# Weight columns of neighbouring projections fetched together, in a ring of pieces of different sizes

## The chip, the cores and the metric

The kernel runs on the 8 cores of one Trainium2 chip. Every core reads all weights from HBM and computes the output for 32 of the 256 tokens. The metric is the device time of the slowest core in microseconds.

## What is computed

One decoder layer on x (256 x 1024, float32). Three mixers work side by side on the normalized tokens, and are merged by gates.

```python
xn = rms_norm(x, norm_gain)
proj = xn @ w_in                      # 1024 x 11840, split in 12
(gla_q, gla_k, gla_v, gla_lr, gla_gate, nsa_q, nsa_kv, nsa_g, nsa_gate,
 mem_q, mem_gate, merge) = jnp.split(proj, [int(c) for c in np.cumsum(SPLITS)[:-1]], axis=-1)
...
y_a = rms_norm(o, gla_out_norm).reshape(B, S, -1) * jax.nn.silu(gla_gate)   # o: chunked linear attention
y_b = o * jax.nn.silu(nsa_gate)       # o: compressed, selected and window attention
y_m = o.reshape(B, S, -1) * jax.nn.silu(mem_gate)   # o: attention to 256 memory tokens
z = jnp.einsum('bscw,cwd->bscd', jnp.stack([y_a, y_b, y_m], axis=2), w_branch)
g = jax.nn.sigmoid(merge.reshape(B, S, N_BRANCH, D_MODEL))
return x + jnp.sum(g * z, axis=2) @ w_out
```

In `w_in` the columns of some projections are neighbours: `nsa_q` and `nsa_kv`, `nsa_kv` and `nsa_g` and `nsa_gate`, `mem_q` and `mem_gate`, and the three parts of `merge`. The other weights are `w_mem_kv` (1024 x 2048), `w_branch` (3 x 1024 x 1024), `w_out` (1024 x 1024) and two of 2048 x 256 for the compression.

## The kernel before

The work is cut into jobs, one for each block of weight columns (`JOB`, from L58): `mga`, `mgb`, `mgm` are the three parts of merge, `gqk`, `gv`, `gg` belong to the linear attention, `nq`, `kv0`, `kv1`, `kv2`, `ng` to the sparse attention, `mq`, `mg`, `mk0`, `mk1`, `mv` to the memory attention, `cmp0`, `cmp1` to the compression, and `za`, `zb`, `zm`, `out` are the last products. A job comes in 4 or 8 pieces of 512 to 536 KB. A piece of most jobs is 128 rows of 1024 columns, that is 4 KB in each partition. A piece of a kv or mk job is 2 blocks of 512 columns (2 rows of 2 KB in each partition), one of a cmp job 4 blocks of 256 (4 rows of 1 KB).

`STREAM` is an order written by hand, in which the 148 pieces are fetched and used (`mga*2 kv0*2 ...`). SP issues them in this order, each by one DMA into one of 15 slots of `raw`. From the sixteenth on it first waits until the piece that had the slot has been read (`raw_used`): `piece_done` counts pieces read by TensorE, `lo_done` blocks split by VectorE.

A job is own or wide, and gqk is both. An own job multiplies the weights with the core's 32 tokens (`own_part`, L702, four column groups beside each other; two recorded matmuls for each written one). It accumulates in one of two PSUM banks; the next but one own job takes the bank again, and first waits (`own_bank_free`) for the copy by ScalarE, or, where the old job is nq, for `q_square` and `q_rope`. A wide job (kv, mk, gqk) multiplies with all 256 tokens at more than bfloat16's precision: ScalarE rounds the weights (`hi`, L1021), VectorE takes the rest (`lo`, L1250), and TensorE makes three products for each of them (L653 to L655 for kv, L660 to L663 otherwise). Wide jobs share one pair of banks, and the next one waits in `wide_banks_free` for `kv_square` and `kv_rope` of the last. A rope step needs, besides, that POOL has finished the item two before it.

Around the pieces every engine has a list of steps in `ORDER`, also by hand, in which `*n` stands for the next n pieces. On SP these are small inputs between the pieces: `x.0`, `x.1` (the tokens), `rope`, `mask`, `sums`, `gla` (nine DMAs: the second compression weights in rows of 256 B, and small tables) and `mem`, the memory tokens, which take the place of temporaries of the rope steps:

```python
            def memory():

                sp.wait_ge(kv_rope_done.sem, kv_rope_done.all())
                sp.wait_ge(q_rope_done.sem, q_rope_done.of())
                sp.dma_start(memx[:, :, :], io["mem"][0].rearrange("(t p) n -> p t n", p=P)).then_inc(mem_in, 16)
```

On TensorE they are transposes of x (`xt_turn`), of keys and queries (`k_turn`, `q_turn`), `alpha` and `decay` of the linear attention, `s`, `p_turn`, `pv` of the window and selected attention, `att` and `own_att` of the linear one, `cs` and `kc`, `vc` of the compressed one, `mt_turn`, `ms`, `mp_turn` of the memory one, `mixed` (products with the attention weights that gv and mv need) and `fold`, which brings an own job's result into shape.

Of the kernel before, what the change touches and what calls it, by code (L numbers as in the profile page):

```python
# [99 lines left out]
RAW_SLOTS, SPLIT_SLOTS, STAGES = 15, 3, 2  # L100
SPLIT = [(tick, d) for tick, (job, _) in enumerate(TICKS) if job in WIDE for d in range(JOB[job][3])]

# [8 lines left out]
        decay.3 k_turn.2.1 *1 s.0 s.1 *1 s.2 p_turn.0 *2 s.3 pv.0 p_turn.1 p_turn.2 *4 pv.1 *5 pv.2 fold.gqk *1
        p_turn.3 *2 cmp_fold.0 *2 own_att.0 kc *2 own_att.1 *2 cs att *5 mixed.a.1 *1 cmp_fold.1 *2 fold.ng cs_turn
        mixed.a.0 *1 vc *1 mt_turn.0 o_cmp *1 pv.3 mt_turn.1 *1 mt_turn.3 *3 mt_turn.2 *3 yb_turn *7 fold.mq *5
        fold.mgb *7 mk_sum ms *5 mp_turn mixed.m.0 *2 mixed.m.1 fold.gv *2 fold.mgm *6 fold.mg *7 fold.mv *10
        fold.za *9 fold.zb *1 fold.zm *8 fold.out
""",
    "act": """
        x_stat.0 x_stat.1 hi xt_hi.2 xt_hi.3 xt_hi.1 hi xt_hi.0 hi hi hi hi hi hi sincos kv_square.0.1
        kv_square.0.0 hi kv_rstd.0.0 hi hi vc_turned.1 own_copy.mga hi vc_turned.0 kv_rstd.0.1 hi lr_out hi
        gate_exp.mga hi hi kv_square.1.0 kv_square.1.1 own_copy.gg kv_rstd.1.0 hi gate_exp.gg k_turned.1.0  # L120
        kv_rstd.1.1 hi hi hi k_turned.1.1 hi hi q_square hi alpha_log.1 hi alpha_log.0 kv_square.2.0 kv_rstd.2.0
        kv_square.2.1 hi decay_exp.0 decay_exp.1 q_rstd k_turned.2.0 decay_exp.2 kv_rstd.2.1 q_turned decay_exp.3
        k_turned.2.1 s_exp.0 hi hi s_exp.1 hi own_copy.cmp0 s_exp.2 s_exp.3 hi mem_square.0 hi hi hi own_copy.gqk
        gq_out cmp_gelu.0 own_copy.cmp1 cs_exp gates_exp own_copy.ng mem_square.1 mem_rstd cmp_gelu.1 gate_exp.ng hi mt_hi.0
        mt_hi.3 own_copy.mgb own_copy.mq mt_hi.1 mt_hi.2 hi hi hi hi hi hi hi hi hi mk_square.0 hi hi
        hi hi hi own_copy.mgm gate_exp.mgb hi mk_square.1 mk_rstd ms_exp own_copy.gv own_copy.mg own_copy.mv
        gate_exp.mg own_copy.za gate_exp.mgm own_copy.zb own_copy.zm own_copy.out
# [1566 lines left out]
```

## Time and profile before

| | |
|---|---|
| median of 3 runs | 281.19 us (280.41 to 283.75) |
| the profiled execution | 281.44 us |
| its span on the slowest core, core 6 | 279.6 us |
| spans of the 8 cores | 273.6 to 279.6 us |
| TensorE matmuls busy | 227.4 us, 81% of the span |
| main DMA queue | 81.44 MB in 30,467 packets, 92.2% of the 16 engines' span |
| read from HBM | 81.29 MB, 291 GB/s over the span |

The span runs from the first to the last instruction of a core, and the time of the execution is a little longer. The DMA share is the time that packets took, over 16 engines; a share near 1 means that the queue always had packets. Each digit of the page's slices stands for 7 us.

### The profile page before, as it was taken

To read this page: it belongs to the slowest core of one execution; us is meant where nothing else is said; L and a number is where in the kernel's file an instruction comes from. 1 tells how busy PE (TensorE), PEld (TensorE's weight loads), DVE (VectorE), ACT (ScalarE), POOL (GpSimd) and SP (SyncE) were. 2 spreads that over 40 slices of the span, in tenths; PEclk is the share of its full clock that TensorE was granted. 3 is DMA by queue.
4 is the path that set the end of the run, shared out by engine and by line. 5 is a ranking of instruction groups with operands and counts; after the bars stand their busy time and mean duration, and the time that the engine had idled before them with its cause. 6 is when DMAs were issued, how large, how long until landed. Compare 5 with 4: busy or idle time off the path is not lost.

```text
span 279.6 us, 4776 instructions; the slowest of 8 cores (273.6 to 279.6 us)
## 1 busy us (share of the span) xinstructions
PE 227.4 (81%) x1941; PEld 139.8 (50%) x1941; DVE 86.7 (31%) x177; ACT 90.6 (32%) x208; POOL 34.9 (12%) x51
## 2 busy tenths in 40 slices
PE   1089969787999999999989877979958877675863
PEld 0057736452666557786776445867826531110120
DVE  1365233165336215331330465542230201000020
ACT  3463644237047344500251464332350002200100
POOL 4000450374101480001300000000000000000000
PEclk9999999997599999999998999999995995555556
DMA  6989999979999399999999999999999999999960
GB/s 175 272 262 332 317 351 276 326 223 367 262 314 333 97 278 311 313 293 316 291 322 332 282 334 259 354 310 309 326 271 332 309 311 336 346 335 345 318 226 27
DMA packets 30488, 81.73 MB, mean 292 GB/s; under 512 B 4491, under 2 KB 9442, under 8 KB 30467
## 3 DMA queue, kind: packets, MB, share of 16 engines
q1 hardware_dynamic: 30467, 81.44, 92.2%
q8 instruction: 15, 0.25, 0.3%
q14 instruction: 6, 0.05, 0.1%
HBM read 81.29 MB, written 0.13 MB: 291 GB/s over the span
## 4 chain that ended last, share of the span: by engine, by line
PE 53%; DMA 32%; DVE 5%; ACT 5%; issue 2%; POOL 1%; SPq 1%; ACTq 0%; POOLq 0%; DVEq 0%
DMA raw<-in_w_branch 11%; PE ps L702 11%; DMA raw<-in_w_out 7%; DMA raw<-in_w_in 6%; PE ps L660 5%; DMA raw<-in_w_mem_kv 4%; PE ps L662 4%; PE ps L663 4%; PE ps L653 4%; PE ps L655 3%; PE ps L654 3%; PE ps L584 3%; DMA xtok<-in_x 3%; PE ps L690 3%; PE ps L950 2%
## 5 line engine op out<-in xcount | busy, mean ns | idle before, releaser
L1250 DVE TENSOR_TENSOR wlo<-raw,whi 128x512 fp32r<-128x512 f32 x48 | 35.1, 740 | 41.9 <-ACT whi L1021 41.9
L702 PE MATMUL ps<-raw,xon 128*32 128x256 f32 x576 | 45.6, 417 | 2.4 <-ACT stage L980 2.4
L1021 ACT CAST whi<-raw 128x512 fp32r<-128x512 f32 x48 | 29.1, 619 | 47.9 <-PE ps L663 18.0
L660 PE MATMUL ps<-xth,whi 128*128 128x256 f32 x96 | 28.5, 297 | 3.1 <-issue 1.6
L662 PE MATMUL ps<-xtl,whi 128*128 128x256 f32 x96 | 27.1, 282 | 0.0
L663 PE MATMUL ps<-xth,wlo 128*128 128x256 f32 x96 | 27.1, 282 | 0.0
L653 PE MATMUL ps<-whi,xth 128*128 128x512 f32 x48 | 21.0, 437 | 5.7 <-DVE wlo L1250 4.6
L702 PEld LDWEIGHTS ps<-raw,xon 128*32 128x32 f32 x576 | 15.8, 115 | 18.0 <-issue 9.3
L1014 ACT COPY stage<-ps 128x256 f32<-128x256 f32 x13 | 4.9, 375 | 61.3 <-PE ps L702 61.3
L660 PEld LDWEIGHTS ps<-xth,whi 128*128 128x128 f32 x96 | 18.3, 190 | 8.7 <-issue 8.3
L655 PE MATMUL ps<-whi,xtl 128*128 128x512 f32 x48 | 19.8, 412 | 0.0
L654 PE MATMUL ps<-wlo,xth 128*128 128x512 f32 x48 | 19.7, 410 | 0.0
L662 PEld LDWEIGHTS ps<-xtl,whi 128*128 128x128 f32 x96 | 18.3, 191 | 0.0
L663 PEld LDWEIGHTS ps<-xth,wlo 128*128 128x128 f32 x96 | 18.3, 191 | 0.0
L653 PEld LDWEIGHTS ps<-whi,xth 128*128 128x128 f32 x48 | 9.5, 198 | 13.2 <-issue 5.4
L979 ACT ACT_TABLE_LOAD x6 | 7.7, 1283 | 14.9 <-PE ps L817 9.8
L1558 POOL TENSOR_TENSOR share_b<-share_c,vect 64x480 f32<-64x480 f32 x8 | 11.4, 1429 | 6.3 <-DVE share_c L1244 5.8
L702 PE MATMUL ps<-raw,branch_m 128*32 128x256 f32 x64 | 8.7, 634 | 4.3 <-DMA raw<-in_w_branch 4.3
L702 PE MATMUL ps<-raw,branch_b 128*32 128x256 f32 x64 | 8.6, 634 | 3.3 <-DMA raw<-in_w_branch 3.3
L655 PEld LDWEIGHTS ps<-whi,xtl 128*128 128x128 f32 x48 | 9.6, 199 | 2.3
L654 PEld LDWEIGHTS ps<-wlo,xth 128*128 128x128 f32 x48 | 9.6, 200 | 1.7
L584 PE MATMUL ps<-ident,xtok 128*128 128x128 f32 x16 | 3.9, 426 | 7.4 <-DVE xtok L1468 7.4
(226 smaller groups left out, 307.5 us busy)
## 6 DMA issues: line engine op xcount, KB each, us to landing
raw<-in_w_in SPq DMA_DIRECT2D x76, 512.0 KB, 12.5
raw<-in_w_branch SPq DMA_DIRECT2D x24, 512.0 KB, 16.5
raw<-in_w_mem_kv SPq DMA_DIRECT2D x16, 512.0 KB, 14.5
raw<-in_w_in SPq DMA_DIRECT2D x8, 536.0 KB, 13.5
raw<-in_w_in SPq DMA_DIRECT2D x8, 520.0 KB, 13.3
raw<-in_w_out SPq DMA_DIRECT2D x8, 512.0 KB, 19.8
raw<-in_w_cmp_k SPq DMA_DIRECT2D x4, 512.0 KB, 13.9
raw<-in_w_cmp_v SPq DMA_DIRECT2D x4, 512.0 KB, 13.6
```

The source lines that it names most:

```text
L584: ins = pe.transpose(bank[0:m, n * k:(n + 1) * k], src, ident[0:k, 0:k])
L653: pe.matmul(o, xth[:, k, own], hi, start=start, stop=False)
L654: pe.matmul(o, xth[:, k, own], lo, start=False, stop=False)
L655: ins = pe.matmul(o, xtl[:, k, own], hi, start=False, stop=stop)
L660: pe.matmul(o, hi[:, c], xth[:, k, :], start=start and m % 2 == 0, stop=False, skip_group_check=True)
L662: pe.matmul(o, hi[:, c], xtl[:, k, :], start=False, stop=False, skip_group_check=True)
L663: ins = pe.matmul(o, lo[:, c], xth[:, k, :], start=False, stop=stop, skip_group_check=True)
L690: ins = pe.matmul(own_bank(job)[u * GN:(u + 1) * GN, 0:CHID], blocks[:, int(job[3]), k, :, :].rearrange("p g n -> p (g n)"), w[:, d, :], s ...
L702: ins = pe.matmul(o, own_x(job, k, q), cols, start=start, stop=stop, skip_group_check=True)
L1021: act.copy(hi_part(tick, d), unsplit(tick, d)).then_inc(hi_done.sem, 1)
L1250: tt(lo_part(tick, d), unsplit(tick, d), hi_part(tick, d).bitcast(F32), ALU.subtract).then_inc(lo_done.sem, 1)
L1558: tt(dst, src, pe_, ALU.add).then_inc(cmp_blocks_done.sem, 1)
```

## The change

The four pairs of neighbouring columns become loads of one DMA per 128 rows: `mab` (mga and mgb, rows of 8 KB), `nk` (nq and kv0, 6 KB), `kn` (kv2 and ng, 6.2 KB) and `qg` (mq and mg, 8 KB). The kv0 and kv2 parts come in 8 pieces of one block instead of 4 of two. A piece of a pair is read by the own part first, then by the wide part, and is freed when both are done. 124 pieces are left of 148. `raw` keeps its size, 16,080 floats a partition (15 x 1072), but a piece takes only its own width, one behind the other, and starts again at 0 where it would pass the end. The waits are worked out ahead (`place_pieces`): a piece waits for the last own reader and the last wide reader of what it covers. `STREAM` and all lists of `ORDER` are new.

```diff
-JOB = {"mga": ("w_in", C_MERGE, D, 1, 8), "mgb": ("w_in", C_MERGE + D, D, 1, 8), "mgm": ("w_in", C_MERGE + 2 * D, D, 1, 8),
+LOAD = {"mab": ("w_in", C_MERGE, 2 * D, 1, 8), "mgm": ("w_in", C_MERGE + 2 * D, D, 1, 8),
+        "gqk": ("w_in", C_GQ, D, 1, 8), "gv": ("w_in", C_GV, D, 1, 8), "gg": ("w_in", C_LR, RANK + D, 1, 8),
+        "nk": ("w_in", C_NQ, D + NCOL, 1, 8), "kv1": ("w_in", C_NKV + NCOL, NCOL, 2, 4),
+        "kn": ("w_in", C_NKV + 2 * NCOL, NCOL + NG + D, 1, 8), "qg": ("w_in", C_MQ, 2 * D, 1, 8),
...
+SHARED = {"mab": {"mga": 0, "mgb": D}, "nk": {"nq": 0, "kv0": D}, "kn": {"kv2": 0, "ng": NCOL}, "qg": {"mq": 0, "mg": D}}
...
 STREAM = """
-    mga*2 kv0*2 gg*1 kv0*2 gg*1 mga*2 gg*1 mga*4 kv1*2 gg*5 kv1*2 nq*4 kv2*1 nq*1 kv2*1 nq*3 kv2*2 cmp0*4 gqk*4
-    cmp1*1 gqk*3 cmp1*1 gqk*1 ng*2 cmp1*1 ng*1 cmp1*1 ng*3 mq*1 ng*2 mq*5 mgb*2 mq*2 mgb*6 gv*3 mk0*1 mgm*1 mk0*2
...
+    mab*2 kv1*3 mab*3 kv1*1 mab*3 nk*1 gg*4 nk*1 gg*2 nk*4 gg*1 nk*2 gg*1 kn*8 gqk*4 cmp0*1 gqk*1 cmp0*2 gqk*3
+    cmp0*1 cmp1*4 qg*8 mk0*3 mgm*1 mk0*1 gv*2 mgm*3 mk1*1 mgm*1 mk1*1 gv*1 mk1*2 gv*1 mgm*1 gv*4 mgm*2 mv*4 za*1
...
-RAW_SLOTS, SPLIT_SLOTS, STAGES = 15, 3, 2
+RAW_FLOATS, SPLIT_SLOTS, STAGES = 16080, 3, 2
...
+def place_pieces():
+
+    places, readers, waited = [], [], {"own": -1, "wide": -1}
+    at = 0
+    for tick, (load, _) in enumerate(TICKS):
+        size = LOAD[load][2] * LOAD[load][3]
+        at = 0 if at + size > RAW_FLOATS else at
+        mine = []
+        for name, kind in (("own", OWN), ("wide", WIDE)):
+            over = [n for n, (first, end) in enumerate(places) if first < at + size and at < end and jobs_of(n, kind)]
+            if over and over[-1] > waited[name]:
+                waited[name] = over[-1]
+                mine.append((name, over[-1]))
+        places.append((at, at + size))
+        readers.append((mine, waited["own"]))
+        at += size
...
-                if tick >= RAW_SLOTS:
-                    for done in raw_used(tick - RAW_SLOTS):
-                        sp.wait_ge(*done)
+                for kind, earlier in READ_FIRST[tick]:
+                    sp.wait_ge(*raw_used(kind, earlier))
```

The start on VectorE, before. `xtok` are the tokens, normalized in place; `xtl` is the low part of their transpose; `wlo` is the split of a block of weights.

```order
L1498 TENSOR_TENSOR xon<-xon,vect 128x256 [waits dve_chain]
L1468 TENSOR_SCALAR xtok<-xtok,rsx 128x1024 [waits x_stat_done] x2
L1255 SCALAR_TENSOR_TENSOR xtl<-ps,vect,xth 128x256 [waits xt_hi_done]
L1255 SCALAR_TENSOR_TENSOR xtl<-ps,vect,xth 128x256
L1255 SCALAR_TENSOR_TENSOR xtl<-ps,vect,xth 128x256 [waits xt_hi_done]
```

And now.

```order
L1522 TENSOR_TENSOR xon<-xon,vect 128x256 [waits dve_chain]
L1274 TENSOR_TENSOR wlo<-raw,whi 128x512 [waits hi_done]
L1492 TENSOR_SCALAR xtok<-xtok,rsx 128x1024 [waits x_stat_done] x2
L1279 SCALAR_TENSOR_TENSOR xtl<-ps,vect,xth 128x256 [waits xt_hi_done]
L1279 SCALAR_TENSOR_TENSOR xtl<-ps,vect,xth 128x256
L1274 TENSOR_TENSOR wlo<-raw,whi 128x512 [waits hi_done]
```

The split of kv1's first block stands ahead of the normalization of both halves of x.

The start on SP, before: pieces are the lines with `raw`.

```order
L523 DMA xtok<-in_x 128x1024
L517 DMA xot<-in_x_own 128x256
L520 DMA vec<-in_vectors 54x128
L514 DMA raw<-in_w_in 128x1024
L523 DMA xtok<-in_x 128x1024
```

And now.

```order
L550 DMA xtok<-in_x 128x1024
L547 DMA vec<-in_vectors 54x128
L541 DMA raw<-in_w_in 128x2048
L553 DMA pos_i<-in_positions 128x2x1
L555 DMA pos_i<-in_own_positions 128x1
L556 DMA inv<-in_rope_inv 128x32
L557 DMA qk_norm<-in_nsa_q_norm 128x64
L558 DMA qk_norm<-in_nsa_k_norm 128x192
L544 DMA xot<-in_x_own 128x256
L541 DMA raw<-in_w_in 128x2048
L550 DMA xtok<-in_x 128x1024
```

The second half of x stands behind two pieces of 1 MB, where it stood behind one of 0.5 MB.

TensorE at the first user of nq's bank, before: it is gqk0, behind kv2, the cmp0 pieces and two scores (`kt,qt`: step s).

```order
L878 MATMUL ps<-kt,qt 128x256 [waits k_turned_done,masks_copy_done,decay_exp_done,q_turned_done]
L878 MATMUL ps<-kt,qt 128x256
L881 MATMUL ps<-causal_b,ident_b 128x512
L702 MATMUL ps<-raw,xon 32x256 [waits xt_lo_done,kv_rope_done,kv_square_done,raw_in10,q_rope_done,q_square_done]
L702 MATMUL ps<-raw,xon 32x256 x3
```

And now it is ng in kn0. Shown is all that stands between gg7, the piece behind nk7, and kn0 (`share_v`: vc_turn, `share_k`: k_turn, `stage`: fold).

```order
L611 MATMUL ps<-ident,share_v 128x128 [waits gate_exp_done,kv_square_done]
L611 MATMUL ps<-ident,share_v 128x128 x3
L611 MATMUL ps<-ident,share_k 128x128 [waits k_turned_done,kv_finish_done]
L611 MATMUL ps<-ident,share_k 128x128 x3
L751 MATMUL ps<-ident,stage 128x4x32 [waits vc_turned_done,own_copy_done]
L751 MATMUL ps<-ident,stage 128x4x32
L726 MATMUL ps<-raw,xon 32x256 [waits xt_lo_done,kv_rope_done,kv_square_done,raw_in10,q_rope_done,q_square_done]
```

The wait for `q_rope`, and that for `kv_rope` of the last kv job, now stand one piece and a few small steps behind nk7, with which both jobs end; before, gqk0 came six pieces behind nq's end and four behind kv2's.

## Rows read from the trace of the kernel before

**Rows 1.** The page: busy times, granted clock, DMA share in 40 slices, main queue.

```profile
span 279.6 us, 4776 instructions; the slowest of 8 cores (273.6 to 279.6 us)
...
PE 227.4 (81%) x1941; PEld 139.8 (50%) x1941; DVE 86.7 (31%) x177; ACT 90.6 (32%) x208; POOL 34.9 (12%) x51
...
PEclk9999999997599999999998999999995995555556
...
DMA  6989999979999399999999999999999999999960
...
q1 hardware_dynamic: 30467, 81.44, 92.2%
```

**Rows 2.** Windows of core 6: us, busy and count per engine, clock, DMA share, GB/s.

```profile
56.00:64.00 8.00, 7.02 (x48) 4.55 (x46) 4.96 (x6) 3.38 (x11) 6.08 (x4) 1.00 0.73 217
...
88.00:104.00 16.00, 15.36 (x83) 8.38 (x86) 4.03 (x12) 6.72 (x20) 8.29 (x9) 1.00 0.70 209
```

**Rows 3.** The second of these windows on core 1, then on core 7.

```profile
88.00:104.00 16.00, 15.36 (x89) 8.89 (x88) 3.84 (x9) 6.85 (x19) 9.06 (x9) 1.00 0.67 224
...
88.00:104.00 16.00, 15.36 (x82) 8.28 (x80) 4.11 (x12) 6.62 (x19) 8.19 (x9) 1.00 0.97 313
```

**Rows 4.** Timeline of SP: start us, us, what is issued, count.

```profile
47.59 2.68 SPq L541 DMA_DIRECT2D w<-in_w_cmp_k  x2
...
50.31 8.71 SPq L541 DMA_DIRECT2D w<-in_w_cmp_v  x2
...
61.73 3.70 SPq L514 DMA_DIRECT2D raw<-in_w_in  x7
...
80.97 1.46 SPq L514 DMA_DIRECT2D raw<-in_w_in  x2
...
95.84 0.38 SPq L556 DMA_DIRECT2D share_m<-in_mem  x1
```

**Rows 5.** Windows of core 6 by the kind of weights that arrive.

```profile
77.50:84.20 6.70, 6.70 (x52) 4.46 (x45) 2.84 (x5) 3.18 (x7) 0.00 (x0) 1.00 0.99 316
...
104.00:134.00 30.00, 30.00 (x286) 22.00 (x285) 10.88 (x19) 9.38 (x28) 2.31 (x2) 1.00 0.98 306
...
145.00:224.00 79.00, 67.47 (x670) 49.01 (x673) 27.62 (x52) 26.30 (x56) 0.00 (x0) 0.94 1.00 311
...
224.00:266.00 42.00, 29.93 (x254) 7.65 (x246) 1.80 (x5) 4.02 (x11) 0.00 (x0) 0.58 1.00 332
```

**Rows 6.** Timeline of PE: start us, us, operation, count, idle time before it.

```profile
13.69 2.79 PE L584 MATMUL ps<-ident,xtok 128*128 128x128 f32 x12 [7.42 <-DVE xtok L1468]
...
24.73 0.39 PE L653 MATMUL ps<-whi,xth 128*128 128x512 f32 x1
...
25.41 0.39 PE L653 MATMUL ps<-whi,xth 128*128 128x512 f32 x1
...
66.73 1.79 PE L763 MATMUL ps<-walpha,lrt 48*128 48x512 f32 x2
...
88.15 1.08 PE L690 MATMUL ps<-raw,share_b 128*64 128x256 f32 x8
...
135.39 0.64 PE L702 MATMUL ps<-raw,xon 128*32 128x256 f32 x8
...
135.91 0.62 PE L702 MATMUL ps<-raw,xon 128*32 128x256 f32 x8
...
145.43 4.05 PE L702 MATMUL ps<-raw,xon 128*32 128x256 f32 x40
```

**Rows 7.** Windows of core 6 around the first fall of the clock.

```profile
64.00:68.00 4.00, 2.39 (x14) 0.70 (x6) 2.21 (x9) 2.78 (x9) 1.34 (x2) 0.88 1.02 407
68.00:72.00 4.00, 4.00 (x12) 1.20 (x12) 2.27 (x6) 1.53 (x4) 1.67 (x2) 0.50 0.98 298
```

**Rows 8.** End of the chain that ended last: start us, us, what.

```profile
255.53 19.42 DMA raw<-in_w_out
...
275.00 0.90 PE ps L702 x8
```

More of the change, by code:

```diff
@@ L104 @@
+PLACE, READ_FIRST, RAW_SEMS = place_pieces()
+SPLIT = [(tick, d) for tick in range(NTICK) for job in jobs_of(tick, WIDE) for d in range(BLOCKS[job])]
 ORDER = {
     "sp": """
-        x.0 xo vectors *1 x.1 *3 rope *12 sums *1 mask *12 gla *18 mem *101
+        x.0 vectors *1 rope xo *1 x.1 *5 mask *8 sums *16 gla *16 mem *77
 """,
     "pe": """
-        xt_turn.2 xt_turn.1 xt_turn.3 *1 xt_turn.0 *10 vc_turn.1 *6 vc_turn.0 *1 fold.mga k_turn.0.1 *4 k_turn.0.0
-        *5 fold.gg k_turn.1.0 alpha.0 *1 alpha.1 *1 k_turn.1.1 *8 decay.0 decay.1 decay.2 q_turn *1 k_turn.2.0 *1
@@ L111 @@
[L111 to L115, printed above, removed]
+        xt_turn.3 xt_turn.1 *1 xt_turn.2 *1 xt_turn.0 *14 k_turn.1.0 fold.mga *4 fold.mgb *7 k_turn.1.1 vc_turn.0
@@ new lines @@
+        *1 vc_turn.1 k_turn.0.0 fold.gg *1 k_turn.0.1 alpha.0 alpha.1 *2 decay.0 decay.1 q_turn *2 decay.2 *3
+        decay.3 *1 k_turn.2.0 k_turn.2.1 *1 s.0 fold.ng s.1 *1 s.2 p_turn.0 *2 s.3 p_turn.1 *1 pv.0 p_turn.2 *1
+        pv.1 *4 p_turn.3 fold.gqk pv.2 *2 cmp_fold.0 *2 kc own_att.0 *1 own_att.1 cmp_fold.1 *2 cs att pv.3
+        mixed.a.1 *1 cs_turn vc *1 mt_turn.0 *1 mixed.a.0 o_cmp *2 mt_turn.1 mt_turn.3 mt_turn.2 *1 yb_turn *5
+        fold.mg fold.mq *14 mk_sum *1 ms *4 mp_turn mixed.m.1 fold.gv mixed.m.0 *10 fold.mgm *7 fold.mv *15 fold.za
@@ L116 @@
+        fold.zm fold.zb *8 fold.out
 """,
     "act": """
[L118 to L127, printed above, removed]
+        x_stat.1 x_stat.0 hi hi xt_hi.2 xt_hi.3 xt_hi.1 xt_hi.0 hi hi hi hi hi sincos hi hi kv_square.1.1
@@ L128 @@
+        s_exp.3 own_copy.gqk gq_out own_copy.cmp0 cmp_gelu.0 own_copy.cmp1 mem_square.1 cmp_gelu.1 mem_square.0
+        cs_exp mem_rstd mt_hi.0 mt_hi.1 mt_hi.3 hi mt_hi.2 hi hi hi own_copy.mq hi hi hi hi hi own_copy.mg
+        gate_exp.mg mk_square.0 hi hi hi hi hi hi hi mk_square.1 mk_rstd own_copy.gv ms_exp own_copy.mgm
+        own_copy.mv own_copy.za gate_exp.mgm own_copy.zb own_copy.zm own_copy.out
 """,
     "dve": """
-        x_norm.0 x_norm.1 xt_lo.2 xt_lo.3 xt_lo.1 lo xt_lo.0 lo lo lo lo lo angles lo lo kv_rope.0.0 kv_rope.0.1 lo
```

147 lines of the change are left out of this document (74 added, 73 removed).

## The prediction, made before the changed kernel ran

> **What bounds the kernel now.** I read the page first [rows 1]. The span is 279.6 us. TensorE is busy for 81% of it, but the weight queue holds the 16 DMA engines for 92.2%, 257.8 us, and the DMA line of the slices is 9 nearly everywhere. The kernel reads 81.4 MB and is bound by that stream; what can be won is a hole in the stream, a better rate in it, or the ends. The ends: the chain goes from the landing of the last piece of w_out to one piece of matmuls at 275.00 [rows 8], so some 4.6 us of the span lie behind the stream, and nothing of that is edited.
>
> The holes are in two windows [rows 2]. From 56 to 64 us the share is 0.73: 8 x 0.27 = 2.2 us idle. From 88 to 104 it is 0.70: 16 x 0.30 = 4.8 us. On two other cores the second window has 0.67 and 0.97 [rows 3], so it is not of one size everywhere. The timeline of SP says where they come from [rows 4]. The nine small DMAs of the step gla occupy SP from 47.59 to 61.73, while pieces already issued run out: the first hole. After the pieces issued from 80.97 on (1.46 us) SP issues nothing until 95.84, because the step mem waits for kv_rope and q_rope, and all later pieces stand behind it: the second. Outside, saturated windows move 306 to 332 GB/s [rows 5].
>
> TensorE is the second resource. From 88.15 to 145.43 it never pauses for long [rows 6]: there it is the engine that frees slots.
>
> **The change part by part.** *Longer rows.* mab and qg have rows of 8 KB in place of two of 4 KB, nk and kn 6 KB and 6.2 KB in place of 4 KB and 2 KB: 4 x 8 x 128 = 4096 packets fewer, the same bytes. No row of this trace is longer than 4 KB in a weight piece, so I bound it. The window in which the w_cmp_k pieces with rows of 1 KB arrive has 316 GB/s, that of w_branch and w_out, all 4 KB, 332 [rows 5]. Per packet and engine that is 16 x 1024 / 316 = 52 ns and 16 x 4096 / 332 = 197 ns, or 145 ns for 3072 B more, which leaves 3.5 ns that belong to the packet alone: 4096 x 3.5 / 16 = 0.9 us. The upper bound charges every slow stretch to the number of packets. 257.8 us x 16 over 30,467 packets and 81.44 MB [rows 1], of which some 27,400 carry data, and 197 ns for one of 4096 B: 27,400 a + 19,883 (197 - a) = 4.10 million ns (the completion packets taken off), so a = 24 ns, and 6.1 us in all. Below nothing: the 29.6 MB of the four pairs at the slowest saturated rate, 306, instead of 316 [rows 5], would be 3.1 us lost. I take 0.9 us, from the only stretches of a single row size.
>
> The Trainium skill ("Perfetto Trace Analysis", section DMA Optimizations) says that going from 2 KB to 4 or 8 KB "can dramatically improve throughput". By this trace four times the row length gained 5%. By that rule the end of the range at 6.1 us, or more, would be the value; rival 1 has that result, worked out from the rows.
>
> *SP.* 24 pieces fewer are issued. The step gla now stands behind kn2 with pieces of 0.5 to 0.8 MB ahead of it, and mem behind gqk7. With about ten such pieces, some 7 MB, in the ring, the 14.1 us of SP that gla costs are less than the 7 / 0.31 = 22 us of queued data. I expect the first hole gone: 2.2 us. For mem: SP gets there when the ring has let gqk7 in, that is when kn5 has been read. kn6 and kn7 still land after that (1.6 MB, 5 us), and kv_rope of kv2 needs at most the 95.84 - 88.15 = 7.7 us that it took before [rows 4, 6], 13 us together, while about 7 MB or 22 us are queued. The second hole goes too: 4.8 us. Together 7.0 us.
>
> *The start.* x's second half is now issued behind two pieces of 1 MB, and VectorE has the split of kv1's first block ahead of x_norm, so TensorE's first transposes, at 13.69 before [rows 6], come 1.6 MB or 5 us and about another 1.5 us later. The ring holds nine pieces (7.3 MB) and 1.5 MB of x and tables ahead of the first wait, 8.8 / 0.3 = 29 us; mab0 is used by about 23. The cover holds, and if it did not, each us late past 29 would be one.
>
> *TensorE's load by position.* This is the part that costs. The new order has mga and mgb first, which need little of TensorE, and one kv job instead of two; what TensorE does per MB is pushed behind nk. From rows [rows 6]: half of a kv block is 25.41 - 24.73 = 0.68 us, a block 1.37; an own piece with ng's extra columns 135.91 - 135.39 = 0.52. So kn is 8 x 1.89 = 15.1 us. The two alphas took 1.72 us each at half clock, 2 to 3.5 together, take 2.9. From 88.15 to 145.43 the old order did, in 57.3 us, all of gqk, cmp0, cmp1, the decays, the selected attention and GLA's att, with eight ng pieces (4.2) and one of mq (0.4). The new one does the same between kn7 and qg2 without those, with qg0 and qg1 (1.7), and with pv.3, mixed.a.1, cmp_fold.1, fold.ng and a k_turn ahead of it (about 4). Sum 15.1 + 2.9 + 57.3 - 4.6 + 1.7 + 4 = 76.4 us.
>
> Two waits are added on TensorE. ng in kn0 needs the bank of nq, and kv2 needs kv0's, but nq and kv0 now end in the same piece, nk7, two steps earlier: kn0 waits for kv_rope.0 and q_rope, and behind it on TensorE are all later pieces, and with them the slots that SP waits for. Nearest row: 7.7 us for kv2's chain, of which about 3 were a wait for POOL; I take 6 from the end of nk7, itself 2.7 behind its landing (the split and one block). The same at gqk0 behind kn7, partly under decay.3: 2.
>
> So qg2 is read 2.7 + 6 + 76.4 + 2 + 0.9 = 88.0 us after nk7 landed. The ring lets mgm0 in only then. What the stream can move meanwhile: gg7, eight kn, eight gqk, eight cmp, eight qg and three mk0, 25.4 MB, with mem and gla 26.6 MB, at 306 GB/s [rows 5] 87.0 us. Then it is dry: 1.0 us, and about 2 us from an issue to its first packets, a new hole of 3.0 us. Behind it nothing changes in kind: w_branch and w_out come as before.
>
> **The sum.** The profiled execution took 281.44 us (span 279.6), and the median of the runs is 281.19, so the two can be compared directly. 281.4 - 7.0 - 0.9 + 3.0 = 276.5 us. That is 1.7% less; about 2% is what a measurement of this kernel can tell from no change.
>
> **Rivals.** *1. The stream stays full and long rows pay.* If the waits at kn0 and gqk0 cost half, the new hole is gone, and with a packet at 3.5 to 24 ns the time is 281.4 - 7.0 - 0.9 = 273.5 down to 268.3; I put it at 271. For it: 1 us is all that separates the two sums. Against: the window with the shortest rows is nearly as fast as the rest.
>
> *2. Half clock.* TensorE was busy 2.39 of 4 us from 64 to 68, and from 68 to 72 the granted clock was 0.50, 1.2 GHz instead of 2.4 [rows 7]; in the page's slices of 7 us the same fall reads 7 and 5, so about (0.2 + 0.5) x 7 = 5 us of work were lost [rows 1]. The mab pieces use TensorE for 0.9 us of 3.3, and it pauses some 4 us at kn0. One such fall in the stretch that has no slack costs 5 us: 281.5. In a sentence by itself: the Trainium skill ("TensorE: Matmul & The Clock Gate", section What's actually happening) has the clock fall to half behind idling and rise behind sustained work, and this trace agrees.
>
> *3. Slower than before.* The same place, the hole ahead of mgm0. It decides once qg2 is read 4.9 us later than worked out, as the hole then exceeds 7.9 us. Two falls between kn0 and qg2, 2 x 5 = 10 us, give 286.5. For it: before, the fall came behind a thin stretch, and the new order has more of them. Against: from 77 to 140 us, the densest part, the slices read 9.
>
> *4. The rows are cut to 4 KB again*, and only the order acts: 277.4.
>
> **How the numbers follow.** Forecast 0.40 (its own range 274 to 279), rival 1 0.25, rival 2 0.17, rival 3 0.10, rival 4 0.08. The range takes in rival 2 and most of rival 1 and half of rival 3's way: 269 to 284. Faster by over 2% (below 275.6): rival 1 and a third of the forecast, 0.38. Slower by over 2% (above 286.8): half of rival 3, 0.05. Within: 0.57.
>
> **What would show it.** In the changed profile: no share under 0.9 where gla and mem are issued; a hole of about 3 us between 150 and 175 us, behind which SP waits for a matmul of qg; TensorE's first transposes at 19 to 21 us; idle time on TensorE ahead of kn0 with rope_b as its releaser; packets of the main queue at 30,467 - 4096 - 24 x 16 = 25,987; the mab stretch between 306 and 320 GB/s. The prediction is wrong if mab and qg stretches run at 335 or more, if SP still stands idle at mem with the stream dry, or if the half clock shows between kn0 and qg2.

## The result, and the profile after

The changed kernel took 294.63 us (median of 4 runs, 290.90 to 296.27), the kernel before on the same chip 282.47 (280.41 to 284.51). The ratio is 1.044, interval 1.027 to 1.061: slower, where 276.5 with a range of 269 to 284 was predicted. The profiled execution took 293.6 us. Some executions find one die at a lower granted clock and are some per cent longer; the ratios here and below compare the others. The page, to be held against [rows 1]:

```profile
span 291.8 us, 4767 instructions; the slowest of 8 cores (276.2 to 291.8 us)
...
PE 226.9 (78%) x1941; PEld 148.1 (51%) x1941; DVE 88.4 (30%) x177; ACT 86.9 (30%) x206; POOL 36.7 (13%) x51
...
PE   0002779978887799959999999988979977767665
...
PEclk9999959879999799986999996899999989955558
...
DMA  6499983799999999949458689399999999999991
GB/s 176 116 324 319 282 284 150 225 297 319 340 322 343 288 318 315 368 131 352 144 191 299 234 287 349 87 279 365 343 310 268 357 347 280 314 317 336 351 410 66
...
q1 hardware_dynamic: 25987, 81.44, 85.3%
```

TensorE's sum is the same (226.9 us against 227.4). The queue was busy for 85.3% of 291.8 = 248.9 us, 8.9 less than before, and idle for 21 us more. The holes in the DMA line have moved: one in the second slice (7.3 to 14.6 us), one in the seventh, a series from the 18th to the 26th. The cores now end between 276.2 and 291.8 us; before, between 273.6 and 279.6.

**The start.** Beginning of the chain of the slowest core, core 0 (start us, us, what), then windows of it (columns as in rows 2):

```profile
7.33 14.20 DMA xtok<-in_x
...
24.95 0.52 ACT whi L1045
25.49 0.69 DVE wlo L1274
26.18 1.34 DVE xtok L1492 x2
27.65 1.94 PE ps L611 x8
```

```profile
7.00:14.00 7.00, 0.00 (x0) 0.00 (x0) 0.00 (x0) 0.00 (x0) 0.00 (x0) 1.00 0.42 116
...
48.00:56.00 8.00, 8.00 (x66) 4.96 (x64) 2.64 (x10) 2.62 (x5) 3.68 (x7) 0.82 0.41 117
...
120.00:134.00 14.00, 10.93 (x78) 7.64 (x77) 5.42 (x12) 5.84 (x16) 2.99 (x4) 0.84 0.70 243
```

In the kernel before the same load reads:

```profile
2.47 8.55 DMA xtok<-in_x
```

The first of the windows on core 6:

```profile
7.00:14.00 7.00, 0.60 (x2) 0.50 (x2) 1.71 (x5) 0.93 (x3) 0.00 (x0) 1.00 1.00 294
```

On core 0 x.1 is issued at 7.33 and lands at 21.5, where it landed at 11.0 before: the five rope transfers, x_own and two pieces of 1 MB are ahead of it. From 7 to 14 us the stream moves only 116 GB/s there, but that is the slowest core: on the eight cores the window reads 116 to 299, and x.1 lands at 14.7 to 21.5. On each of them the first transposes start 6.1 us behind this landing (before, 2.7 us), since both statistics of x on ScalarE now stand behind it (its list has x_stat.1 ahead of x_stat.0; before, it was the other way round), and VectorE splits kv1's first block before x_norm. So they start at 20.9 to 27.7 us on the eight cores, on core 0 at 27.65; before at 12.6 to 13.8, on core 6 at 13.69 [rows 6]. TensorE frees its first slots late, and from 48 to 56 us the stream of core 0 is nearly dry (0.41).

**The middle.** SP's timeline, core 0 (start us, us, what is issued, count), answers to [rows 4]:

```profile
129.84 0.38 SPq L583 DMA_DIRECT2D share_m<-in_mem  x1
130.31 0.42 SPq L541 DMA_DIRECT2D raw<-in_w_cmp_k  x1
130.78 6.03 SPq L541 DMA_DIRECT2D raw<-in_w_cmp_v  x4
145.62 28.69 SPq L541 DMA_DIRECT2D raw<-in_w_in  x8
174.35 1.82 SPq L541 DMA_DIRECT2D raw<-in_w_mem_kv  x3
185.75 0.34 SPq L541 DMA_DIRECT2D raw<-in_w_in  x1
```

mem still waits for kv_rope, and the stream runs out in front of it (0.70 from 120 to 134 us). Then the eight qg pieces are issued one by one over 28.7 us, as TensorE frees room, and mgm0 at 185.75. From mgm0 on 61 pieces of 512 KB = 32.0 MB are left. The kernel before has a piece with as much left (mk1's first). One fence for each, its issue and its way to landing:

```profile
L541 SPq DMA_DIRECT2D raw<-in_w_in x1: 340/340/340, 185.8 to 185.8; - x1
...
DMA to landing us min/median/max: 5.0/5.0/5.0
```

```profile
L514 SPq DMA_DIRECT2D raw<-in_w_mem_kv x1: 378/378/378, 163.0 to 163.0; - x1
...
DMA to landing us min/median/max: 12.8/12.8/12.8
```

By this piece the difference is made. Before, it was issued at 163.0 into a queue that held 12.8 us of work, and landed at 175.9; 99.1 us later the last piece had landed. After, it was issued at 185.8 into an empty queue and landed at 190.8, and the last piece 96.8 us later. TensorE reads late, and the stream waits for room. What it did from the landing of nk7 to that issue, on core 0 and on core 6, the second fastest:

```profile
88.40:185.80 97.40, 90.91 (x718) 63.81 (x716) 39.07 (x73) 37.80 (x96) 24.27 (x20) 0.91 0.81 269
```

```profile
77.80:169.90 92.10, 85.07 (x718) 59.08 (x716) 39.92 (x73) 37.80 (x96) 24.51 (x20) 0.98 0.85 282
```

Length less busy time is idle: 6.5 and 7.0 us. One less the granted clock, times the length, is what the half clock cost, TensorE being busy in it: 8.8 and 1.8 us. The rest is work at full clock: 82 and 83 us.

### The profile page after: what moved, and what is told of

Read it like the earlier page. It is cut to its first block, busy times and chain, and to the rows that moved or that the text cites. A ratio compares the mean times of both kernels' runs of the same rounds, so it can differ in the third digit from the quotient of the medians.

```text
span 291.8 us, 4767 instructions; the slowest of 8 cores (276.2 to 291.8 us)
## 1 busy us (share of the span) xinstructions
PE 226.9 (78%) x1941; PEld 148.1 (51%) x1941; DVE 88.4 (30%) x177; ACT 86.9 (30%) x206; POOL 36.7 (13%) x51
## 3 DMA queue, kind: packets, MB, share of 16 engines
q1 hardware_dynamic: 25987, 81.44, 85.3%
## 4 chain that ended last, share of the span: by engine, by line
PE 56%; DMA 24%; ACT 8%; DVE 6%; issue 4%; SPq 2%; ACTq 0%; DVEq 0%
PE ps L726 12%; DMA raw<-in_w_branch 10%; DMA raw<-in_w_in 9%; PE ps L683 5%; DMA xtok<-in_x 5%; PE ps L685 4%; PE ps L686 4%; PE ps L676 4%; PE ps L974 4%; PE ps L677 3%; PE ps L678 3%; PE ps L611 3%; PE ps L714 3%; DVE xtl L1279 2%; PE ps L919 2%
## 5 line engine op out<-in xcount | busy, mean ns | idle before, releaser
L1274 DVE TENSOR_TENSOR wlo<-raw,whi 128x512 fp32r<-128x512 f32 x48 | 37.3, 784 | 54.1 <-ACT whi L1045 53.9
L683 PE MATMUL ps<-xth,whi 128*128 128x256 f32 x96 | 29.3, 305 | 3.0 <-DVE wlo L1274 2.0
L676 PE MATMUL ps<-whi,xth 128*128 128x512 f32 x48 | 23.3, 485 | 4.4 <-DVE xtl L1279 2.2
L677 PE MATMUL ps<-wlo,xth 128*128 128x512 f32 x48 | 21.1, 440 | 0.0
L678 PE MATMUL ps<-whi,xtl 128*128 128x512 f32 x48 | 20.7, 432 | 0.0
L685 PEld LDWEIGHTS ps<-xtl,whi 128*128 128x128 f32 x96 | 19.2, 200 | 0.0
L686 PEld LDWEIGHTS ps<-xth,wlo 128*128 128x128 f32 x96 | 19.2, 200 | 0.0
L1004 ACT ACTIVATE xth<-ps,vect 128x256 fp32r<-128x256 f32 x16 | 6.4, 476 | 22.2 <-PE ps L611 22.2
L678 PEld LDWEIGHTS ps<-whi,xtl 128*128 128x128 f32 x48 | 10.5, 218 | 2.6
L1540 POOL TENSOR_TENSOR rope_a<-rope_a,rope_b 128x256 f32<-128x256 f32 x7 | 5.7, 816 | 45.3 <-DVE rope_b L1243 44.9
L989 PE MATMUL ps<-xrs,ones 128*128 128x32 f32 x2 | 0.6, 396 | 13.8 <-DVE xrs L1515 13.8
## 6 DMA issues: line engine op xcount, KB each, us to landing
raw<-in_w_in SPq DMA_DIRECT2D x28, 512.0 KB, 10.4
```

The source lines that it names most:

```text
L676: pe.matmul(o, xth[:, k, own], hi, start=start, stop=False)
L677: pe.matmul(o, xth[:, k, own], lo, start=False, stop=False)
L678: ins = pe.matmul(o, xtl[:, k, own], hi, start=False, stop=stop)
L683: pe.matmul(o, hi[:, c], xth[:, k, :], start=start and m % 2 == 0, stop=False, skip_group_check=True)
L685: pe.matmul(o, hi[:, c], xtl[:, k, :], start=False, stop=False, skip_group_check=True)
L686: ins = pe.matmul(o, lo[:, c], xth[:, k, :], start=False, stop=stop, skip_group_check=True)
```

## The experiments

**Is it the start, the order, or the rows?** Two runs mend the start, one cuts the rows, one gives the late start to the kernel before. e1 has SP's head as before, e2 also this:

```diff
-        x.0 vectors *1 rope xo *1 x.1 *5 mask *8 sums *16 gla *16 mem *77
+        x.0 xo vectors *1 x.1 *3 rope *3 mask *8 sums *16 gla *16 mem *77
 act (e2)
-        x_stat.1 x_stat.0 hi hi xt_hi.2 xt_hi.3 xt_hi.1 xt_hi.0 hi
+        x_stat.1 x_stat.0 xt_hi.2 xt_hi.3 xt_hi.1 xt_hi.0 hi hi hi
 dve (e2)
-        lo x_norm.0 x_norm.1 xt_lo.3 lo xt_lo.2 xt_lo.1 xt_lo.0 lo
+        x_norm.0 x_norm.1 xt_lo.3 lo xt_lo.2 xt_lo.1 xt_lo.0 lo lo
```

> The changed kernel with one edit: SyncE's first steps are issued as in the kernel before (x.0, x_own, vectors, one piece, x.1, three pieces, and only then the five small transfers of the rope tables). Theory S (start): in the changed kernel TensorE's first transposes of x came at 20.9 to 27.7 us on the eight cores instead of 12.6 to 13.8, since the small transfers, x_own and x.1 stand behind or between pieces of 1 MB; TensorE then frees slots late, the stream runs dry near 48 us and again in the middle. By it: first transposes below 18 us on all cores, no landing gap over 6 us between 40 and 60 us, and 8 to 14 us less than the changed kernel, 281 to 287 us. Theory O (order and ring): TensorE's work is pushed behind kv0 and kn, and the coarse 1 MB pieces of mq and mg are fetched only as they are read; the start does not matter to that. By it: the gaps between 125 and 190 us stay and the time falls by at most 3 us, 291 to 295 us.

> As the run before, and also VectorE's x_norm and ScalarE's x_hi ahead of the split of the first kv1 block. Theory S: the split waits for the landing of kv1's first piece (23.4 us in the changed kernel, first transposes 27.7), so this edit brings the transposes to 13 to 15 us and takes another 1 to 3 us off: 279 to 285 us. Theory O: as the run before, 291 to 295 us; a difference between the two runs under 1 us.

Measured: e1 1.034 times the kernel before (1.024 to 1.045), e2 1.033 (1.021 to 1.045). First transposes at 19.5 to 20.3 and 16.4 to 17.7 us, both later than theory S had them. In e2 they come 5.0 us behind x.1's landing on all cores, since x_stat.1 still stands ahead of x_stat.0 on ScalarE; no run puts these two back. The dry stretch near 50 us is gone; the gaps from 120 to 185 us stay. About 1 point of the 4.4 is this part of the start, which the intervals do not separate from none. In the profiles nk7 lands at 76.8 to 81.1 us on all sixteen cores, where the changed kernel had 76.7 to 88.4, and the slowest core issues mgm0 at 177.8 to 179.1 instead of 185.8. Neither theory had it whole: the start makes some cores late, the middle all of them.

```diff
-                sp.dma_start(raw_piece(tick), src).then_inc(raw_sem(tick), 16)
+                cuts = [0] + [n for n in JOBS_OF[load].values() if n] + [width]
+                for a, b in zip(cuts, cuts[1:]):
+                    sp.dma_start(raw_piece(tick)[:, :, a:b], src[:, :, a:b]).then_inc(raw_sem(tick), 16)
```

> The changed kernel with every piece of the four pairs fetched by two transfers, one for each projection's columns, into the same place: rows of 2 to 4 KB again, 4096 packets more, everything else as it is. If long rows pay as the upper bound of the prediction had it (24 ns a packet), the time rises by up to 6 us, to 300 us; at the value taken there (3.5 ns) by 1 us, 295 to 296 us; if long rows themselves cost (a slower rate in the mab and qg stretches), it falls by 1 to 3 us. 24 to 32 more issues on SyncE lie in its waits and cost nothing, except 1 us at the start, where the first transfers stand behind one another.

Measured: 1.043 (1.036 to 1.050), the changed kernel's own ratio. The loss is there without long rows, so ring and order make it; no run separates these two. What the rows are worth in this kernel is under what this pair can tell: the changed kernel's own interval is 1.7% to either side, 5 us.

```diff
-        x.0 xo vectors *1 x.1 *3 rope *12 sums
+        x.0 vectors *1 rope xo *3 x.1 *12 sums
```

> The kernel before with the changed kernel's head: x.0, vectors, one piece, the rope transfers, x_own, two pieces, x.1. Nothing else is changed. Theory S: first transposes at 17 to 20 us instead of 13, since these pieces are of 0.5 MB; the slots that TensorE frees come 4 to 7 us later, and the time rises by 2 to 6 us, to 284 to 288 us. Theory O: the stream has 15 slots ahead and the time stays within 1.5 us of 282.5.

The edit has three pieces between x_own and x.1, where the text says two: 2 MB of pieces are ahead of x.1, as in the changed kernel.

Measured: 1.025 (1.018 to 1.032), 287.74 us: theory S, at the upper end. First transposes at 20.2 to 22.6 us, 8 later, and 6.8 us of time. The piece with 32.0 MB left is issued at 167.0 to 170.3 us instead of 158.6 to 164.0. The hole at mem grows: kv_rope comes later, mem is issued at 100.5 to 101.7 us instead of 92.4 to 97.8, and from 84 to 116 us the DMA share is 0.67 to 0.78 instead of 0.82 to 0.97 on the eight cores (core 0, its columns as in rows 2):

```profile
93.00:110.00 17.00, 16.36 (x92) 8.91 (x91) 4.08 (x12) 7.64 (x23) 9.07 (x9) 1.00 0.45 131
```

TensorE works through this hole (16.4 of 17 us): the hole is not what makes it late.

**What holds the middle?** e5 to e7 start from e2, e8 from the kernel before. e5's dummies (ahead of vc_turn.1, k_turn.0.0, fold.gg and gqk0):

```diff
+            def warm(place, count):
+                for _ in range(count):
+                    pe.matmul(ps[:, OUT_BANK, :].rearrange("p (k n) -> p k n", k=2), xth[:, 0, 0:P],
+                              xth[:, 0:2, :], start=True, stop=True, skip_group_check=True)
-        *1 vc_turn.1 k_turn.0.0 fold.gg *1 ... decay.3 *1 k_turn.2.0
+        *1 warm.0.3 vc_turn.1 warm.1.5 k_turn.0.0 warm.2.3 fold.gg *1 ... decay.3 warm.3.12 *1 k_turn.2.0
```

> The second run (SyncE's head, VectorE and ScalarE at the start as before), and 23 matmuls of 128x512 on constant data into a bank that nothing uses yet, put where TensorE waits: 3, 5 and 3 ahead of three steps behind gg7, just ahead of kn0, and 12 ahead of gqk0. In the runs so far the span from nk7's landing to mgm0's issue is 81 to 83 us of work at full clock, 6.5 to 8 us idle, and 1.7 to 10.2 us lost to the half clock; the falls follow the pauses at kn0 (84 to 88 us), at gqk0 (120 to 124 us) and the narrow matmuls of about 160 to 168 us. Theory C (clock): with the pauses filled the falls near 90 and 122 us go, 5 to 7 us of TensorE's time are won on the cores with three falls, and the kernel takes 4 to 6 us less than the second run, some 3% over the kernel before becoming 1 to 2%. Theory W (work): TensorE's load alone sets mgm0's time, the falls come anyway, and the dummies cost 0 to 2 us: 0 to 1% slower than the second run.

Measured: 1.022 (1.017 to 1.028), 286.9 us, 1.1 points or 3 us below e2: the way of theory C, somewhat under its size. By the time alone it is not secured: e2's interval (1.021 to 1.045) overlaps, and that of e6, e2's kernel but for one load and run on the same chip as e5, begins at 1.027. The clock is clearer. First e2, core 1: the whole stretch, then windows of 4 us around two pauses and one at a third fall; then e5's slowest core.

```profile
78.30:177.80 99.50, 91.94 (x718) 64.22 (x716) 38.42 (x73) 37.82 (x96) 23.79 (x20) 0.90 0.84 264
84.00:88.00 4.00, 1.58 (x12) 0.83 (x8) 2.61 (x9) 3.67 (x13) 2.67 (x4) 0.94 0.87 226
88.00:92.00 4.00, 3.74 (x23) 2.56 (x24) 2.33 (x5) 2.76 (x7) 3.81 (x3) 0.50 0.95 231
120.00:124.00 4.00, 1.42 (x10) 0.65 (x11) 2.88 (x6) 3.25 (x11) 2.89 (x4) 0.70 0.13 53
124.00:128.00 4.00, 4.00 (x24) 3.17 (x23) 0.00 (x0) 0.96 (x3) 0.09 (x1) 0.50 0.79 260
...
172.00:176.00 4.00, 4.00 (x20) 4.00 (x20) 0.13 (x1) 0.00 (x0) 0.00 (x0) 0.50 1.03 363
```

```profile
82.60:175.90 93.30, 91.61 (x739) 64.53 (x737) 40.19 (x73) 37.74 (x96) 24.53 (x20) 0.96 0.84 268
```

TensorE is busy 1.58 and 1.42 of 4 us, and the clock is at 0.50 behind each. e2 has the first of these falls on eight cores and the second on six, e5 neither on any; the third, at 163 to 175 us, stays on all. The clock cost 10.0 us of 99.5 in e2 and 3.7 of 93.3 in e5. mgm0 is issued at 169.1 to 175.9 us (e2: 172.2 to 177.8).

```diff
-        ... sums *16 gla *16 mem *77
+        ... sums *16 gla *24 mem *69
```

> The second run, with the load of the memory moved eight pieces later on SyncE (behind the third piece of qg), so that cmp0, cmp1 and qg do not stand behind its wait for kv_rope. Theory T (TensorE frees the slots): the stream's gap of 7 to 9 us near 120 to 130 us closes, but the pieces behind it are landed and not read for longer; mgm0's issue and the time move by less than 1 us. Theory H (hole): a hole in the stream is lost time, as the prediction charged it: 4 to 7 us faster, 284 to 287 us.

Measured: 1.032 (1.027 to 1.036), e2's 1.033: theory T in time, since the 284 to 287 us of theory H lie below the interval. But the gap is not closed, as both theories had it. mem now stands where SP arrives at 138 to 149 us, and the gap begins later and is no shorter (9 to 12 us without a landing between 125 and 146 us), since SP waits for room instead. mgm0 is issued at 167.7 to 180.0 us.

The same in the kernel before:

```diff
-        ... mask *12 gla *18 mem *101
+        ... mask *12 gla *26 mem *93
```

> The kernel before, with mem moved eight pieces later on SyncE. In its profile the share of the DMA engines from 88 to 104 us was 0.70, 4.8 us of hole, which the prediction counted as won in full. Theory H: the hole closes and the time falls by 3 to 5 us, to 276 to 278 us. Theory T: TensorE is busy without a pause from 88 to 145 us and frees the slots; the pieces that the hole delayed had time to spare, and the stream runs into the full ring later: 0 to 1 us.

Measured: 0.997 (0.993 to 1.001), 280.37 against 280.54 us: theory T again. On core 6 the window of [rows 2] that read 0.70 and the two behind it, in this run:

```profile
88.00:104.00 16.00, 15.36 (x86) 8.46 (x83) 3.81 (x11) 7.04 (x22) 9.06 (x9) 1.00 0.98 311
104.00:120.00 16.00, 16.00 (x132) 11.90 (x135) 7.66 (x14) 7.19 (x22) 0.00 (x0) 1.00 0.90 290
120.00:136.00 16.00, 16.00 (x209) 11.60 (x202) 3.40 (x5) 2.71 (x6) 3.08 (x2) 1.00 0.86 272
```

The last two in the kernel before:

```profile
104.00:120.00 16.00, 16.00 (x133) 11.67 (x131) 7.66 (x14) 8.12 (x25) 0.77 (x1) 1.00 0.99 308
120.00:136.00 16.00, 16.00 (x186) 11.57 (x188) 3.40 (x5) 1.78 (x4) 3.08 (x2) 1.00 0.99 300
```

The hole at mem is gone (4.8 us idle before, 0.3 now), and most of it comes back behind (0.3 us idle before, 3.8 now), where SP waits for room. Nothing is won that shows. The prediction had booked 4.8 us for it.

e7 and e13 take work away from TensorE and nothing from the stream, in e2's kernel and in the one before:

```diff
-                        pe.matmul(o, xth[:, k, own], lo, start=False, stop=False)
+                        if job != "kv2":
+                            pe.matmul(o, xth[:, k, own], lo, start=False, stop=False)
... and for gqk the matmul of lo[:, c] likewise
```

> The second run, with the products of the low part of the weights left out in kv2 and gqk (the 16 + 32 matmuls a piece become 16 a piece fewer in all: of three products for each tile of kv2 and of gqk two remain), so the result lacks that correction. By durations of the trace (0.23 us each of 128x512, 0.21 of 128x256) that takes 16 x 0.23 + 32 x 0.21 = 10.4 us of TensorE's work out from between nk7 and mgm0 and nothing from the stream. Theory W (TensorE's load by position sets mgm0): mgm0 is issued 8 to 10 us earlier and the time falls by 6 to 9 us, to 282 to 285 us, until the stream binds. Theory D (DMA: holes from SyncE's waits, the coarse pieces, their latency): 0 to 2 us.

> The kernel before with the same products left out as in the seventh run (the low part of the weights in kv2 and gqk, so the result lacks that correction): 10.4 us less of TensorE's work between 60 and 115 us. Theory B (before is bound by TensorE up to the piece with 32 MB left, and only then by the stream): that piece is issued 5 to 8 us earlier, and the time falls by 1.5 to 3%, to 0.970 to 0.985 (the ring is more nearly in step there, so less than all of it). Theory P (the prediction's: before is bound by the stream, TensorE has slack): 0.995 to 1.00.

Measured: e7 1.015 (1.012 to 1.019), 1.7 points or 5 us below e2 and clear of its interval, just under what theory W gave and well over theory D. mgm0 is issued at 164.0 to 172.7 us (e2: 172.2 to 177.8), some 6 us earlier where 8 to 10 were expected. e7's slowest core:

```profile
78.90:171.20 92.30, 85.66 (x666) 57.30 (x664) 38.25 (x73) 37.70 (x96) 23.84 (x20) 0.87 0.89 282
```

Work at full clock is 92.3 - 6.6 idle - 12.0 for the clock = 73.7 us, 8 less than in e2, but the clock takes 12.0 instead of 10.0. With this work gone the kernel is still 1.5% slower than the one before; what holds that rest stays open. e13: 0.991 (0.987 to 0.996). The piece with 32.0 MB left is issued at 152 to 159 us instead of 159 to 164; 2.5 us are won. That is between the two theories: of 10.4 us of work taken off, a quarter shows in the time. Before, TensorE and the stream are nearly in step.

**The rows by themselves.** Only the weight pieces (77.9 MB; the expectation says 81.0, which is the whole kernel's reading): e9 with long rows, e10 with cut ones.

```diff
-                for kind, earlier in READ_FIRST[tick]:
-                    sp.wait_ge(*raw_used(kind, earlier))
+                size = LOAD[load][2] * LOAD[load][3]
+                for n in range(tick):
+                    over = LOAD[TICKS[n][0]][2] * LOAD[TICKS[n][0]][3]
+                    if n not in landed and PLACE[n] < PLACE[tick] + size and PLACE[tick] < PLACE[n] + over:
+                        landed.add(n)
+                        sp.wait_ge(raw_sem(n), raw_value(n))
```

> The changed kernel's weight pieces alone, in its order and at its places, rows of up to 8 KB: SyncE waits only for the landing of the pieces that a place overlaps, nothing computes, and the output is zeros; x, tables and memory are not loaded. 81.0 MB at the 306 to 332 GB/s of saturated windows is 244 to 265 us. To be compared with the next run. If packets cost 24 ns each (the prediction's upper bound) this one is shorter by 6.1 us, at 3.5 ns by 0.9 us, and longer by up to 3.1 us if long rows are moved at a lower rate.

> As the run before, with each piece of the four pairs fetched by two transfers, one for each projection's columns: rows of 2 to 4 KB, 4096 packets more. By the value the prediction took 0.9 us longer, by its bounds 3.1 us shorter to 6.1 us longer. The third run of the study (the whole kernel with rows cut) had a ratio of 1.043 to before, like the changed kernel's 1.044, so under 1 us is what I expect.

```profile
q1 hardware_dynamic: 22608, 78.00, 96.1%
```

```profile
q1 hardware_dynamic: 27216, 78.00, 96.4%
```

Measured: 251.93 us (251.73 to 252.23) and 255.57 (254.40 to 255.59), 3.6 us apart or 3.64 x 16 / 4608 = 12.6 ns a packet, more than I expected. The gain is not tied to the stretches with long rows: on core 0 the windows from 150 to 240 us, where both have the same rows, read 328 and 322 GB/s, and the spans of core 7 are 0.4 us apart, those of core 0 8.2. So how much of the 3.6 us the length itself makes stays open. What the pair settles is the room: the weights can be had in 252 to 256 us.

**Can it be mended?** e11 and e14 are e5 with mem eight pieces later, 5 dummies ahead of gqk0 in place of 12, and on ScalarE:

```diff
-        kv_square.2.0 decay_exp.3 kv_square.2.1 kv_rstd.2.0 hi own_copy.ng
+        kv_square.2.0 kv_square.2.1 own_copy.ng decay_exp.3 kv_rstd.2.0 hi
```

> The fifth run (start as before, TensorE's pauses filled), with the memory's load eight pieces later and ScalarE's copy of ng's bank moved ahead of the last decay's exponential, so that gqk0 waits about 1.3 us instead of 3.1 (and 5 dummies there instead of 12). Theories W and C together: mgm0's issue 1 to 2 us earlier than in the fifth run and the time 1 to 2 us lower, ratio 1.015 to 1.02 to the kernel before. If the order of TensorE's work were not the bound, it would come to 1.00.

> The eleventh run once more, since its own runs were disturbed and gave no comparison: a ratio of 1.015 to 1.02 to the kernel before by the theories of TensorE's work and clock, 1.00 if TensorE's order were not the bound.

Inconclusive in time: there is no ratio for either. The best of each were 285.65 and 285.38 us, e5's best 285.61. In e14's profile the pause of 3.07 us at gqk0 is 0.71 us; mgm0 is issued at 168.5 to 173.6 us.

e12 is the kernel before with mem later and dummies at its two pauses, e15 also with x.1 second:

```diff
-        x.0 xo vectors *1 x.1 *3 rope *12 sums *1 mask *12 gla *18 mem *101
+        x.0 xo vectors *1 x.1 *3 rope *12 sums *1 mask *12 gla *26 mem *93      (e12; e15: x.0 x.1 xo vectors *4 rope)
-        *4 k_turn.0.0 *5 fold.gg k_turn.1.0
+        *4 warm.0.4 k_turn.0.0 *5 fold.gg warm.2.6 k_turn.1.0
```

> The kernel before with mem eight pieces later and 4 and 6 dummy matmuls where TensorE waits ahead of two k_turn steps (0.9 and 1.5 us; the clock fell behind these, near 67 us, on seven of eight cores). Theory C: the fall of 7 us is gone on most cores, 3.4 us of TensorE's time are won, and since TensorE frees the slots there, 1 to 3 us of the time: 0.990 to 0.997. Theory of the stream alone: no difference to the eighth run, 0.997.

> The twelfth run with x.1 issued second, ahead of x_own, the vectors and the first weight piece. Theory S: first transposes 1 to 2 us earlier than 13 us, and as the fourth run lost 6.8 us for 8 to 9 us of delay, 0.8 us are won for each: ratio 0.990 to 0.996. Theory P: no change to the twelfth run, 0.997.

Measured: e12 0.997 (0.993 to 1.001), e15 0.998 (0.994 to 1.002). The fall near 67 us, before on seven cores, is on none; e12, core 6, against [rows 7]:

```profile
64.00:68.00 4.00, 3.78 (x35) 2.19 (x28) 1.72 (x7) 3.57 (x12) 2.06 (x3) 1.00 0.92 234
68.00:72.00 4.00, 4.00 (x19) 1.88 (x18) 3.62 (x9) 1.64 (x5) 1.67 (x2) 1.00 0.99 275
```

But the time is e8's: theory C missed. So did theory S in e15, and its premise with it: x.1 landed at 6.5 to 8.1 us instead of 10.0 to 10.7, but the first transposes came at 13.7 to 15.5 us, not earlier. x_own and the vectors stand behind x.1 there, x_own landed at 7.1 to 8.9 us instead of 4.3 to 5.7, and ScalarE has its step for x_own ahead of the statistics of x. No version that computes the whole result beat the kernel before by more than its measurement is uncertain; e13 did by 0.9%, and leaves out a correction.

## Why the prediction was wrong

Against the changed kernel's profiled 293.6 us the prediction is 17.1 us short. On core 0, 97.4 us lie between nk7's landing and mgm0's issue where 88.0 were worked out, 9.4 of the 17.1. The prediction gives no time for nk7's landing, so the other 7.7 cannot be split, but they lie ahead: nk7 landed at 88.4 us, on the four cores with the best start at 77 to 79, while the stretch behind mgm0's issue is no longer on core 0 (101.8 us) than on the others (99.9 to 106.9).

Two steps failed: the start, which comes first, and the load of TensorE in the middle with the clock, which weighs more. With the head mended (e2) nk7 lands at 77.6 to 79.8 us, and the ratio is still 1.033 at 290 us, outside the range; there the middle takes up to 99.5 us instead of 88.0.

*The start, "the cover holds": wrong.* I gave 19 to 21 us for the first transposes; the best core had 20.9, the slowest 27.7. I had added x.1's delay as 1.6 MB at the full rate. With the small transfers in front of x.1 the stream moved 116 GB/s on core 0 from 7 to 14 us and 116 to 299 on the eight; with x_own, x.1 and three pieces ahead of the rope tables (e1, e2), 297 to 319 on all sixteen. That both statistics now stand behind x.1's landing was not in the sum either. And the cover was counted in bytes of the ring, though pieces also had to be read by a TensorE that was late.

*The load by position: that it sets mgm0's issue is right, three terms are off.* Waits: 2.7 + 6 + 2 = 10.7 us predicted, 6.5 measured on core 0. Ahead of kn0 there are four pauses of 3.0 us together instead of 6, and they end with ScalarE's copies of v and with POOL's last step on k. At kn0 itself, where I had expected TensorE to wait for rope_b, there is no pause. The pause at gqk0 was 3.07, as own_copy.ng stood behind decay_exp.3:

```profile
92.81 0.66 PE L611 MATMUL ps<-ident,share_v 128*128 128x128 f32 x4 [0.73 <-ACT share_v L1064]
...
94.77 0.66 PE L611 MATMUL ps<-ident,share_v 128*128 128x128 f32 x4 [0.32 <-ACT share_v L1064]
96.69 0.66 PE L611 MATMUL ps<-ident,share_k 128*128 128x128 f32 x4 [1.26 <-POOL share_k L1551]
98.07 0.41 PE L751 MATMUL ps<-ident,stage 128*128 128x128 f32 x2 [0.72 <-ACT share_c L1080]
98.62 1.05 PE L726 MATMUL ps<-raw,xon 128*32 128x256 f32 x8
...
130.58 1.08 PE L726 MATMUL ps<-raw,xon 128*32 128x256 f32 x8 [3.07 <-ACT stage L1038]
```

Work: 76.4 + 0.9 predicted, 82 measured, 4.7 short. Clock: nothing predicted, 8.8 us measured. The sum of the three is the 9.4. e7 shows that this load sets the time in good part; the clock's part is worth about 1.1 points by e5's median, which its interval does not secure.

*The holes, 7.0 us: the 4.8 at mem were no time to be won.* At gla the hole did go (1.00 from 76 to 94 us); what that was worth no run shows. At mem it stayed, 9.3 us of SP waiting, one of the signs that the prediction had named for being wrong; the half clock between kn0 and qg2 was another, and it came too. No time hung on it that shows: e6 and e8 move it for 0.1 and 0.3 points, within their uncertainty. The sum subtracted holes from a stream and added TensorE's hole to it, but with the two in step only the later of the two counts. The first paragraph, "bound by that stream", was wrong in the same way: e13 wins time in the kernel before without touching the stream, and e9 and e10 show that the stream alone, with 3.5 MB / 0.32 = 11 us added for x, tables and memory, is 14 to 18 us shorter.

*Long rows, 0.9 us.* e3 gives no difference, e9 and e10 3.6 us, inside the bounds. The Trainium skill ("Perfetto Trace Analysis", section DMA Optimizations) says that batching small transfers, as from 2 KB to 4 or 8 KB, can improve throughput dramatically; the stream alone agrees in sign, with 1.4%, and in the kernel no difference shows. Packets were 25,987 as worked out. The mab stretch ran at 298 GB/s on core 0 (24 to 36 us) and 333 on core 6 (20 to 36), outside the 306 to 320 on both sides.

*The rivals.* Rival 3 named what happened in the middle: the hole ahead of mgm0, beyond 4.9 us of lateness, through falls of the clock between kn0 and qg2. It had 0.10 and 286.5 us; its falls came on every core, one to three of them, and the start came on top. A fall cost less than its 5 us: the three of core 0 took 8.8 together. It should have had a higher chance: the row behind it was there [rows 7], and the text itself listed two new pauses, which are what the fall follows. Rival 1 and rival 4 were out.

## What to carry to other kernels

When a stream and an engine run nearly in step, a hole in the stream is not time to be booked: find a late piece, read when it was issued and how full the queue then was, and ask what sets that issue. A new wait on the engine that frees room had two prices here, its length and the half clock behind it. Keep the loads that start that engine ahead of large pieces and of small scattered ones, keep the steps that need them in the order of their landing on every engine, and check on all cores, since the slowest decides.

## What the runs showed of the hardware

The clock also falls without a pause. In e2, core 1, TensorE was busy 16.00 of 16 us from 150 to 166 and again from 166 to 182, in part with narrow matmuls (16 to 64 columns, at 161.5 to 164 and 167 to 173 us), and the granted clock was 0.50 from 169.4 to 176.2. The Trainium skill ("TensorE: Matmul & The Clock Gate", section What's actually happening) ties the level to how busy the array has been; here the profile has TensorE busy without a break for 19 us before the fall, so what it counts as busy is not the same thing.

With dummy matmuls in pauses of 0.7 to 3 us the clock stayed up: the two falls that e2 has are on no core in e5, the fall that seven cores have near 67 us before is on none in e12. The rate from 7 to 14 us was 297 to 319 GB/s on all sixteen cores of e1 and e2; with the small transfers ahead of most pieces it was 182 to 250 in e4 and 116 to 299 in the changed kernel, and why it differs so much between cores stays open. One kernel's cores were spread over 15.6 us of span (276.2 to 291.8) with first transposes 6.8 us apart; with the head mended it was 7 to 8.
